# Seventeen lower halves of weight pieces computed by GpSimd in place of VectorE, with the convolution's taps moved up in VectorE's order

### What does this kernel compute?

```python
def first_block(x, ...):
    hn = rms_norm(h, mix_pre_g)
    proj = hn @ w_in                       # q 512 | k 128 | v 128 | u 1024 columns
    attn_out = sliding_window_attention(q, k, v, attn_sinks, rel_bias)   # 8 heads of 64, window 128
    conv_out = conformer_conv(u, ...)      # gated, 31 taps on 512 channels, layer norm, silu, product
    mixed = concatenate([attn_out, conv_out]) @ w_out
    ...                                    # residual, gated feed-forward

def second_block(x, mem, ...):
    ...                                    # w_in_2, three attentions, w_o_2
    x = x + _cross(_rmsnorm(x, norm_cross), _rmsnorm(mem, norm_mem), w_cq, w_ckv, w_co)
    #   k, v = split(_rmsnorm(mem) @ w_ckv)     mem is 256 x 1024, k and v 256 x 512
    ...                                    # gated feed-forward, final norm
```

### What was edited?

Pieces 5 to 21 leave the set that VectorE lowers. GpSimd lowers them instead: up to 6 before its end of the first stage, up to 15 after it has cleared `kp1`, and the rest at the attention steps where VectorE did. VectorE's calls for them are gone, and each was replaced by two more half rows of taps, so that 20 half rows of taps that stood in the attention steps are now issued in the projection.

```diff
@@ -332,7 +332,7 @@
 
 
     plan, first = weight_chunks(I, t2_dram)
-    lows_by_dve = {*range(1, 22), *range(first["chunk"], first["chunk"] + 4)}
+    lows_by_dve = {*range(1, 5), *range(first["chunk"], first["chunk"] + 4)}
     chunk_done = {}
     loaded, sent, lowered, lowered_by_dve = [0], [0], [0], [0]
 
@@ -1397,11 +1397,9 @@
         glu(1, 0)
         some_taps(FIRST_HALVES - 9)
         glu(0, 1)
-        low_by_dve_to(5)
         add_taps(0)
-        some_taps(14)
+        some_taps(16)
         glu(1, 1)
-        low_by_dve_to(6)
         tables_dve()
         DV.wait_ge(l_misc, "all")
         e.tensor_scalar(nsink[:, :], sinks[:, :], -1.0, None, ALU.mult).then_inc(*sm.up("nsink"))
@@ -1412,13 +1410,9 @@
             for th in range(2):
                 some_taps(6)
                 glu(c, th)
-                low_by_dve_to(2 * c + 3 + th)
-                some_taps(8)
+                some_taps(10)
             add_taps(c)
-        for i in range(6):
-            some_taps(16 if i < 5 else 6)
-            if i < 5:
-                low_by_dve_to(first["kvq"] + i + 3)
+        some_taps(96)
         DV.ends("q3")
 
     def mixer1_pool():
@@ -1427,7 +1421,7 @@
         low_to(0)
         for t in range(2, 8):
             x_root(t)
-        low_to(4)
+        low_to(6)
         PL.ends("u0")
         after(PL, "u0")
         for g in range(2):
@@ -1435,6 +1429,8 @@
                 z = 64 * (1 - s_)
                 ins = PL.e.memset(kp1[z:z + 64, 2 * g + s_, :], 0.0)
         ins.then_inc(*pz.up("kp1"))
+        PL.wait_ge(pz, "kp1")
+        low_to(first["kvq"] + 7)
         PL.ends("q3")
 
 
@@ -1757,8 +1753,6 @@
         for i in range(N1 + 3):
             if i < N1:
                 maxima(i)
-            if i in LOW_AT and i > 15:
-                low_by_dve_to(LOW_AT[i])
             if i == 10:
                 o_dve(0)
             if 9 <= i <= 12:
@@ -1792,8 +1786,6 @@
                 z_dve(0, 3)
             if i >= 3 and swa[i - 3][1] == 3:
                 outputs(swa[i - 3][0])
-            if i in LOW_AT and i <= 15:
-                low_by_dve_to(LOW_AT[i])
             if i == N1 + 1:
                 z_dve(0, 0)
         DV.ends("swa")
@@ -1803,6 +1795,8 @@
             if i in (5, 6):
                 s, v, r = mem_cols(i - 5)
                 inverse_rms(s, epsc[:, 0:1], v, r, ("mem", i - 5), (sq, ("mem", i - 5)))
+            if i in LOW_AT:
+                low_to(LOW_AT[i])
             if i in SEND_AT and i >= 20:
                 low_to(SEND_AT[i])
             for tb in conv_step(i - 1):
```

### Where does the old version spend its time?

How to read it: one execution, slowest core, us unless ns; L and a number is a source line. 1 busy time by engine, 2 the same in 40 slices (tenths; PEclk the granted TensorE clock), 3 DMA queues, 4 the chain that set the end, 5 groups by cost and what they waited for, 6 DMA issues and landing times.

```text
span 2304.0 us, 30812 instructions
## 1 busy us (share of the span) xinstructions
PE 2283.1 (99%) x11636; PEld 1919.4 (83%) x11636; DVE 1402.2 (61%) x2229; ACT 974.5 (42%) x1988; POOL 867.9 (38%) x749
## 2 busy tenths in 40 slices
PE   8999999999999999999999999999999999999998
PEld 8788888888888888888898878888888888888887
DVE  7999715945444477776533676154594444447776
ACT  4126734433232344455634765135443323234543
POOL 2000235488787700033112032221448878770003
PEclk9999999999999999999999999999999999999999
DMA  5222134233233368665002001243223323336865
GB/s 160 53 64 79 51 102 145 65 119 119 87 120 105 126 243 285 209 220 136 20 10 71 24 10 37 67 171 111 101 68 108 124 86 127 103 119 247 291 214 194
DMA packets 219589, 275.85 MB, mean 120 GB/s; under 512 B 17259, under 2 KB 144972, under 8 KB 216626
## 3 DMA queue, kind: packets, MB, share of 16 engines
q1 hardware_dynamic: 200594, 210.31, 29.4%
q10 hardware_dynamic: 18848, 63.58, 7.0%
HBM read 205.27 MB, written 68.57 MB: 119 GB/s over the span
## 4 chain that ended last, share of the span: by engine, by line
PE 94%; DVE 2%; ACT 2%; issue 1%; DMA 0%; POOL 0%; SPq 0%; POOLq 0%; DVEq 0%; ACTq 0%
PE P L496 27%; PE P L498 27%; PE P L497 27%; PE P L3166 3%; PE P L3185 2%; PE P L3201 2%; PE P L508 1%; PE P L3123 1%; PE P L1523 1%; PE P L1549 1%; PE P L792 0%; ACT p L3264 0%; DVE stats L3334 0%; DVE s L1741 0%; PE P L1534 0%
## 5 line engine op out<-in xcount | busy, mean ns | idle before, releaser
L496 PE MATMUL P<-ah,wh 128*128 128x512 f32 (+1 forms) x1136 | 441.5, 389 | 1.1 <-POOL wl L462 0.5
L498 PE MATMUL P<-ah,wl 128*128 128x512 f32 (+1 forms) x1136 | 438.9, 386 | 0.0
L497 PE MATMUL P<-al,wh 128*128 128x512 f32 (+1 forms) x1136 | 438.7, 386 | 0.0
L496 PE MATMUL P<-wh,ah 128*128 128x512 f32 (+2 forms) x1128 | 426.0, 378 | 0.0
L498 PE MATMUL P<-wh,al 128*128 128x512 f32 (+2 forms) x1128 | 423.3, 375 | 0.0
L497 PE MATMUL P<-wl,ah 128*128 128x512 f32 (+2 forms) x1128 | 422.9, 375 | 0.0
L578 POOL TENSOR_TENSOR stats<-stats,epsc 128x1 f32<-128x1 f32 x78 | 31.5, 404 | 762.1 <-ACT xn L2012 420.9
L496 PEld LDWEIGHTS P<-ah,wh 128*128 128x128 f32 x1136 | 213.5, 188 | 44.9 <-ACT go L2510 0.8
L498 PEld LDWEIGHTS P<-ah,wl 128*128 128x128 f32 x1136 | 213.3, 188 | 43.4
L497 PEld LDWEIGHTS P<-al,wh 128*128 128x128 f32 x1136 | 213.5, 188 | 41.9
L498 PEld LDWEIGHTS P<-wh,al 128*128 128x128 f32 x1128 | 212.2, 188 | 37.0
(11 more groups left out here) (387 smaller groups left out, 4357.8 us busy)
## 6 DMA issues: line engine op xcount, KB each, us to landing
rf<-ff_rows SPq DMA_DIRECT2D x154, 256.0 KB, 5.3
stage<-in_w_down_dram SPq DMA_DIRECT2D x110, 256.0 KB, 3.9
ff_rows<-sb ACTq DMA_DIRECT2D x22, 1024.0 KB, 5.2
stage<-in_w_gu_dram SPq DMA_DIRECT2D x44, 512.0 KB, 5.0
stage<-in_w_in_dram SPq DMA_DIRECT2D x22, 512.0 KB, 4.0
stage<-in_w_gate_dram SPq DMA_DIRECT2D x22, 512.0 KB, 4.1
stage<-in_w_up_dram SPq DMA_DIRECT2D x22, 512.0 KB, 5.1
ff_rows<-uo ACTq DMA_DIRECT2D x22, 512.0 KB, 3.0
```

The source lines that it names most:

```text
L496: e.matmul(out, lh, rh, start=start, stop=False, skip_group_check=onto)
L497: e.matmul(out, lh, rl, start=False, stop=False, skip_group_check=onto)
L498: return e.matmul(out, ll, rh, start=False, stop=stop, skip_group_check=onto)
```

### What were the times without the change?

| what | value |
|---|---|
| median of three runs | 2306.9 us (2306.83 to 2306.95) |
| span of the profiled execution | 2304.0 us |
| TensorE busy | 2283.1 us (99%) |
| VectorE busy | 1402.2 us (61%) |
| ScalarE busy | 974.5 us (42%) |
| GpSimd busy | 867.9 us (38%) |
| VectorE busy, 180 to 300 us | 95.08 of 120.00 us |
| granted TensorE clock, 0 to 420 us | 1.00 |

### Did it help?

The edit cost 1.0% of the run time.

The changed kernel takes 2330.18 us (2329.21 to 2330.78) against 2306.86 us before: 23.3 us slower, ratio 1.0102 with a 95% interval of 1.0090 to 1.0115. The profiled execution is 2327.8 us long.

The account below looks back on a forecast made before the run. The prediction took TensorE to set the end nearly everywhere. At most 0.5 us gained from fewer late maxima and 0 to 0.5 us lost on staging slots were summed to -0.4 us, giving 2306.5 us, range 2304.8 to 2308.8.

Parts of the forecast that it names:

- What bounds the kernel: Nearly everywhere TensorE sets the end; from 180 to 300 us it is busy 116.84 of 120 us, 3.2 us idle.
- VectorE pays for the moved taps with the lower halves it no longer does, and GpSimd's work costs it nothing: Projection: eleven halves (12.5 us) leave VectorE, 20 half rows of taps (about 12 us) come; it enters the attention unchanged.
- The strongest way to the other side: Projection: GpSimd and VectorE slow one another, 0.6 us per half, VectorE 6.6 us late, 2312.8 us; slower by over 0.2%: 0.06.
- A half ends 1.3 us later on GpSimd, at no cost.: Lower halves on GpSimd end 1.3 us later but no longer stand behind taps; staging slots freed about equally, cost 0 to 0.5 us.
- None of it was on the path in the attention.: Attention: VectorE loses six halves (7 us) and 12 us of taps, none on the path; at most 0.5 us gained.
- Its two small terms: At most 0.5 us gained from fewer late maxima, and 0 to 0.5 us lost on staging slots; summed to -0.4 us.

### Why was the prediction wrong?

The main cause of the 23.3 us: the taps of the convolution are VectorE instructions with two inputs from SBUF, and such a tap and a GpSimd subtraction that reads SBUF do not run at the same time. Each lower half given to GpSimd held VectorE up for about 2.0 us, more than the 1.14 us that doing it itself had cost. That VectorE entered the attention 21.1 us late (200.98 against 179.85 us) is this, and TensorE waited for it. The number that shows it: with nothing changed on VectorE and eleven idle GpSimd subtractions added, whose results nobody uses, the kernel took 2323.03 us, 16.6 us more; with 22 idle memsets at the same points it took 2306.41 us, no different from before.

- **What bounds the kernel.** The prediction said that TensorE sets the end, with 3.2 us of idle time from 180 to 300 us, which leaves little to gain. As a bound on the loss it was no use: before, VectorE was busy for 131.84 of the 134 us from 45 to 179 us (the third busy time in the first line below, the kernel after in the second), and waited only 0.69 us for the first scores. The change used up 1.1 us of the idle time and those 0.7 us; what went beyond these 1.8 us reached TensorE.

```profile
45.00:179.00 134.00, 134.00 (x590) 108.18 (x589) 131.84 (x186) 27.71 (x39) 4.17 (x4) 1.00 0.21 51
45.00:179.00 134.00, 124.38 (x546) 99.89 (x544) 132.97 (x172) 24.61 (x35) 66.31 (x13) 0.98 0.19 43
```

- **The step that failed: VectorE pays for the moved taps with the lower halves it no longer does, and GpSimd's work costs it nothing.** The sum put the eleven halves of the projection (12.5 us saved) against 20 half rows of taps (about 12 us) and had VectorE enter the attention at the same moment. The taps were sized well: putting them back moved VectorE's entry by 13.0 us and the time by 11.8 us. The saving was not there. By the means of its groups from 45 to 205 us, VectorE's taps took 23.5 us longer in all, over the twelve lower halves of that stretch, 2.0 us each; the sum had this term at nothing. (The twelfth is the attention's first, which GpSimd does before VectorE gets there.) That is 23.5 - 12.5 + 13.0, less the 1.8 us that VectorE had been idle: about 22 us, against 21.1 us measured.
- **The strongest way to the other side was the right mechanism with the wrong size.** It had the two engines slow one another by 0.6 us a half, and 2312.8 us; measured were 2.0 us a half, and 2330.18 us. The 0.6 us came from no row. A hint stood in the trace of before: a GpSimd operation on one column took 0.19 us at 21.85 us, and 1.16 us at 22.89 us, beside a VectorE instruction with two SBUF inputs that ran until 23.99 us. A slower kernel, by whatever way, was given a chance of 0.06.

```profile
21.85 0.19 POOL L578 TENSOR_TENSOR stats<-stats,epsc 128x1 f32<-128x1 f32 x1 [4.26 <-ACT n L1052]
22.71 1.28 DVE L1061 SCALAR_TENSOR_TENSOR n<-x,stats,gb 128x1024 f32<-128x1024 f32 x1 [0.27 <-POOL stats L571]
22.89 1.16 POOL L578 TENSOR_TENSOR stats<-stats,epsc 128x1 f32<-128x1 f32 x1 [0.22 <-ACT n L1052]
```

- **"A half ends 1.3 us later on GpSimd, at no cost."** One of them took 37.91 us. TensorE waited 11.6 us for it, from about 169.4 to 181.0 us; in that wait the granted clock fell from 1.00 to 0.50, the level of 1.2 GHz, which it had from 176 to 184 us. But this wait lay inside the time by which VectorE was late anyway: with pauses in VectorE's taps that let GpSimd in, the 11.6 us were gone and the kernel took 2332.32 us.
- **"None of it was on the path in the attention."** Also wrong, by less: with only the attention's six halves on GpSimd the kernel took 2311.23 us, 4.8 us more. GpSimd's reads fall on VectorE instructions that are on the path, such as the scaling of the memory's rows (3.10 us instead of 1.28 us).
- **The sum itself.** Its two small terms, at most 0.5 us gained and 0 to 0.5 us lost, do not give -0.4 us but anything from -0.5 to +0.5 us. That plays no part in the miss.

How late VectorE made its first maxima, and how much longer than before the same profiled execution took:

| what ran | first maxima late, us | execution longer, us |
|---|---|---|
| before, with 22 idle memsets | -0.1 | 0.1 |
| before, with the attention's six halves on GpSimd | 2.3 | 7.4 |
| the change with the 20 half rows of taps put back | 8.1 | 13.5 |
| before, with eleven idle subtractions | 15.7 | 17.1 |
| the change | 21.1 | 23.8 |
| the change with pauses for GpSimd | 22.1 | 25.1 |

Apart from the memsets, the execution is longer by the lateness and another 1.4 to 5.4 us. Part of the rest is TensorE's 2.0 us wait for the memory's rows, which is there in every kernel with the attention's halves on GpSimd and not with the idle subtractions. Part is the clock: with only the attention's halves moved, the granted clock was 0.83 from 180 to 190 and from 200 to 210 us, where the two waits lie, against 1.00 before. By these figures some 6.8 us went at the lower level, which costs at most 3.4 us (an estimate), and 2.3, 2.0 and 3.4 us come to 7.7 us, against 7.4 us. For the other kernels the rest was not taken apart.

The Trainium skill, page "SBUF — State Buffer", section "Who interferes with whom", says that a VectorE instruction with two SBUF inputs contends with a GpSimd instruction that reads SBUF and not with one that only writes it. Both halves of that agree with the runs: taps of 0.74 us became 2.88 us beside the lower halves, and stayed at 0.745 us beside the memsets.

### What carries over to other kernels?

Moving work from a full VectorE to an idle GpSimd frees nothing when both read SBUF and VectorE's instructions take two SBUF inputs: price the move at nearly GpSimd's own length on VectorE, here 2.0 us for a piece that takes GpSimd 2.4 us alone and that VectorE did in 1.14 us. Before trusting that an engine has room, read how long it waits at the next point where all meet; here it was 0.69 us. And do not spend a saving (here the taps moved up) before a run has shown it.

### What did the runs show of the hardware?

A VectorE instruction with one of its two inputs in PSUM was not held up. In the changed kernel the lower half of 110.31 us ended at 113.50 us; by itself it takes some 2.4 us, so GpSimd was at work on it from about 111.1 us. Meanwhile VectorE's gated product (`hp<-P,sg`, `P` in PSUM) took its usual 0.68 us from 111.16 us; the tap behind it was stretched to 2.29 us:

```profile
110.31 3.19 POOL L462 TENSOR_TENSOR wl<-stage,wh 128x1024 fp32r<-128x1024 f32 x1 [7.98 <-ACT wh L456]
111.16 0.68 DVE L1356 TENSOR_TENSOR hp<-P,sg 128x512 f32<-128x512 f32 x1
111.76 2.29 DVE L1213 SCALAR_TENSOR_TENSOR acc<-hp,cwt,acc 128x512 f32<-128x512 f32 x1
```

Which of the two engines stands still is not settled by turns. Most lower halves got in at the next boundary or two between taps (GpSimd started at 88.55 us, the tap at 89.17 us was stretched), but one that started at 142.95 us stood until about 178.5 us while more than fifty taps, issued every 0.66 us, went by at their usual length. With a pause put in behind VectorE's taps, it got in at the pause (23.49 us in all). The Trainium skill, page "SBUF — State Buffer", section "Summary: rules for kernel authors", says that the second of the two to issue blocks until the first finishes; here the wait went on long after the instruction that it first met had ended, and the measurement decides.

The long waits have one thing in common. Over all kernels ten subtractions of GpSimd took over 5 us, and by their ends each got in where VectorE had something other than a tap: right behind its copy `hp<-hp` or its own lower half, together with the gated product, or in the pause. One of them, in the changed kernel:

```profile
132.07 5.70 POOL L462 TENSOR_TENSOR wl<-stage,wh 128x1024 fp32r<-128x1024 f32 x1 [5.81 <-ACT wh L456]
134.82 0.69 DVE L1226 TENSOR_TENSOR hp<-hp 128x527 f32<-128x527 f32 x1
135.44 2.88 DVE L1213 SCALAR_TENSOR_TENSOR acc<-hp,cwt,acc 128x512 f32<-128x512 f32 x1
```

Why some get in between two taps and others only there was not tried and is open.
